# First part of a hybrid decoder step: gate projection tile by tile, logarithms by chunk, another order of loads and norms

**Profile.** The page is one execution under the profiler, slowest core; times in us unless marked ns, Lnnn a source line. Parts: engine busy times, 40 slices in busy tenths (PEclk is TensorE's granted clock), DMA queues, the critical chain, the costliest instruction groups (busy, mean ns, idle before and its releaser), DMA issues.

```text
span 1817.1 us, 26424 instructions; the slowest of 8 cores (1811.2 to 1817.1 us)
## 1 busy us (share of the span) xinstructions
PE 1766.8 (97%) x9845; PEld 941.5 (52%) x9940; DVE 786.9 (43%) x1215; ACT 505.7 (28%) x935; POOL 134.2 (7%) x139
## 2 busy tenths in 40 slices
PE   5999999999999999999999999999999999999997
PEld 3465545544544556555555556565656565644443
DVE  6655525825523511242415150515051505158886
ACT  5645335645621410000000000000000000007787
POOL 1001221222000000000000000000000000000000
PEclk9999999999999999999999999999999999999999
DMA  9951497276564272534334352534344342567432
GB/s 255 233 142 36 155 216 140 37 145 96 173 160 66 41 127 47 85 55 72 69 63 77 54 86 47 87 53 76 64 68 72 60 81 48 95 116 142 97 86 93
DMA packets 66772, 177.91 MB, mean 98 GB/s; under 512 B 27476, under 2 KB 28884, under 8 KB 62808
## 3 DMA queue, kind: packets, MB, share of 16 engines
q0 software_dynamic: 28960, 108.60, 36.6%
q1 hardware_dynamic: 37400, 67.10, 11.7%
q10 hardware_dynamic: 288, 0.52, 0.1%
HBM read 259.90 MB, written 18.87 MB: 153 GB/s over the span
## 4 chain that ended last, share of the span: by engine, by line
PE 92%; DMA 2%; DVE 2%; issue 1%; ACT 1%; SPq 0%; DVEq 0%; ACTq 0%; POOLq 0%
PE pf L282 89%; DMA arena<-xp 2%; PE pf L287 1%; DMA arena<-w_k 1%; DVE arena L1836 1%; PE pf L462 0%; PE pf L390 0%; PE pf L450 0%; SPq L2424 0%; PE pf L520 0%; PE pf L342 0%; DVE arena L1707 0%; PE pf L483 0%; DVE arena L1914 0%; PE pf L484 0%
## 5 line engine op out<-in xcount | busy, mean ns | idle before, releaser
L282 PE MATMUL pf<-arena 128*128 128x512 bf16 (+2 forms) x8809 | 1690.8, 353 | 14.1 <-DVE arena L1796 4.0
L282 PEld LDWEIGHTS pf<-arena 128*128 128x128 bf16 x8904 | 866.6, 98 | 812.2 <-issue 26.9
L1826 DVE TENSOR_TENSOR arena<-pf,arena 128x384 bf16<-128x384 f32 x132 | 73.6, 558 | 606.9 <-PE pf L282 606.9
L1126 ACT ACTIVATE arena<-pf 128x384 bf16<-128x384 f32 x132 | 64.8, 491 | 894.4 <-PE pf L282 894.4
L1836 DVE TENSOR_TENSOR arena<-pf,arena 128x512 f32<-128x512 f32 x396 | 271.6, 691 | 64.4 <-DVE arena L1836 51.6
L2293 POOL DMA_DIRECT2D arena<-w_f x44 | 31.0, 704 | 677.0 <-PE pf L282 648.0
L287 PE MATMUL pf<-arena 128*128 128x128 bf16 x556 | 42.4, 230 | 20.2 <-DVE arena L1484 9.8
L287 PEld LDWEIGHTS pf<-arena 128*128 128x128 bf16 x556 | 36.9, 103 | 29.3 <-issue 23.8
L1484 DVE SCALAR_TENSOR_TENSOR arena<-arena 128x2048 bf16<-128x2048 f32 x17 | 39.9, 2349 | 19.4 <-ACT arena L868 19.4
L1796 DVE TENSOR_TENSOR arena<-pf,arena 128x512 f32<-128x512 f32 x36 | 24.5, 689 | 51.9 <-PE pf L282 51.9
L2336 POOL TENSOR_TENSOR arena<-arena 128x1024 f32<-128x1024 f32 x16 | 30.5, 1906 | 135.2 <-ACT arena L973 135.2
(11 more groups left out here) (169 smaller groups left out, 822.3 us busy)
## 6 DMA issues: line engine op xcount, KB each, us to landing
arena<-w_f POOLq DMA_DIRECT2D x44, 1024.0 KB, 12.7
arena<-w_f POOLq DMA_DIRECT2D x11, 2048.0 KB, 16.1
arena<-xm SPq DMA_DIRECT2D x18, 1024.0 KB, 11.8
arena<-w_tok POOLq DMA_DIRECT2D x8, 2048.0 KB, 24.7
arena<-xp SPq DMA_DIRECT2D x8, 1024.0 KB, 18.9
arena<-st SPq DMA_DIRECT2D x16, 512.0 KB, 5.6
sso<-arena SPq DMA_DIRECT2D x16, 512.0 KB, 3.3
arena<-w_out POOLq DMA_DIRECT2D x4, 2048.0 KB, 22.2
```

The source lines that it names most:

```text
L282: mm = nc.tensor.matmul(o, lhsT=lhs(k), rhs=rhs(k), start=k == 0, stop=k == nk - 1)
L1126: nc.scalar.activation(out=m.sg[q % 2][:, 0:n], in_=src[:, 0:n], func=AF.Silu).then_inc(s.act_sg.mark(u, c, gi, drains=("f1", u, c, gi, 0) ...
L1826: nc.vector.tensor_tensor(out=m.hT[fb % 2][:, j, t0 * 128:t1 * 128], in0=src[:, 0:n], in1=m.sg[q % 2][:, 0:n], op=ALU.mult).then_inc(s.dve ...
```

**Starting point.**

| | before |
|---|---|
| time, median of 3 runs | 1816.98 us (1815.76 to 1817.99) |
| profiled execution: its time, and its span on the slowest core | 1818.12 us, 1817.1 us |
| TensorE matmul busy | 1766.8 us, 97% of the span |
| VectorE, ScalarE, GpSimd busy | 786.9, 505.7, 134.2 us |
| mean granted TensorE clock, by core | 0.993 to 0.997 of full speed |
| HBM | 259.90 MB read, 18.87 MB written |

**Reference program.**

```python
a = rmsnorm(h, g_mix)
z = a @ w_in                              # columns q | k | v | r | alow | u | vg
log_a = log_sigmoid(alow @ w_a2 + b_a) / 16
# recurrence per head, in chunks:
S_new = exp(b_last) * S + (kb * exp(b_last - b)).T @ vb      # b = cumsum(log_a)
o = o_inter + masked_att @ vb
h = h + concatenate([o, m]) @ w_out       # m: the spatial gate's result
f = rmsnorm(h, g_ffn)
```

**Change tried.** In `p1` and `p0` the gate and the first key block are computed tile by tile (128 columns each) as soon as one tile is transposed, in place of all four tiles at once (512 columns). The order of TensorE's calls in the first part is another. The logarithm is taken for each of four chunks behind its exponential, in place of one for the group. ScalarE takes the first half of the transposed copies of prior tiles 2 to 7; VectorE takes the copies of the gain rows. VectorE's and ScalarE's lists are reordered: the norms of the prior tiles stand earlier, those of the main tiles later, between the copies of `state_u`. The three small loads move from SyncE to ScalarE's queue; the key weights are loaded one or two tiles earlier; the main tiles from the third on wait until the second value weight has landed. Some PSUM banks are dealt out anew, and `ss` moves. Near the middle of the kernel, the sums of output tiles 0 and 1 stand earlier in VectorE's list.

```diff
-    "gm": (0, 1, 2, 3), "S": (4, 5), "U": (0, 1, 2, 3),
-    ("al", "p1"): 4, ("la", "p1"): (5, 0, 1, 2), ("k", "p1"): (3, 4, 5, 0),
-    ("al", "p0"): 1, ("la", "p0"): (2, 3, 4, 5), ("k", "p0"): (0, 1, 2, 3),
+    ("al", "p1"): 4, ("la", "p1"): (0, 1, 2, 4), ("k", "p1"): (3, 5, 0, 2),
+    ("al", "p0"): 4, ("la", "p0"): (4, 6, 7, 4), ("k", "p0"): (1, 3, 5, 0),
...
+    def pieces(o, lhs, g, ts):
+        for t in ts:
+            i = t - TILES[g][0]
+            normed(g, t)
+            for k in range(16):
+                mm = nc.tensor.matmul(o[:, 128 * i:128 * i + 128], lhsT=lhs(k), rhs=m.apT[:, PREV_SLOT[g] + i, k, :],
+                                      start=k == 0, stop=k == 15)
+        return mm
+    def alow_of(g, *ts):
...
+        mm = pieces(ps.ap[BANK["al", g]], lambda k: m.walow4[:, k, :], g, ts)
...
+    def keys_of(g, c, *ts):
...
+        mm = pieces(ps.ap[BANK["k", g][c]], lambda k: m.Wc[0][:, c, k, :], g, ts)
...
TensorE:
     gain_rows()
-    for t in (4, 5, 6, 7):
-        x_tr("p", t, 0, 1)
-    alow("p1")
+    x_tr("p", 4, 0, 1)
+    x_tr("p", 5, 0, 1)
+    alow_of("p1", 4)
+    x_tr("p", 6, 0, 1)
+    alow_of("p1", 5)
+    x_tr("p", 7, 0, 1)
+    alow_of("p1", 6)
+    alow_of("p1", 7)
+    keys_of("p1", 0, 4, 5, 6, 7)
     x_tr("p", 0, 0, 1)
-    keys("p1", 0)
-    x_tr("p", 1, 0, 1)
     decay("p1")
     keys("p1", 1)
+    alow_of("p0", 0)
+    keys_of("p0", 0, 0)
+    x_tr("p", 1, 0, 1)
+    alow_of("p0", 1)
+    keys_of("p0", 0, 1)
+    keys("p1", 2)
+    kd_tr("p1", 0)
     x_tr("p", 2, 0, 1)
-    keys("p1", 2)
+    alow_of("p0", 2)
+    keys_of("p0", 0, 2)
     x_tr("p", 3, 0, 1)
+    alow_of("p0", 3)
     keys("p1", 3)
-    alow("p0")
-    kd_tr("p1", 0)
+    keys_of("p0", 0, 3)
     decay("p0")
-    keys("p0", 0)
     kd_tr("p1", 1)
     keys("p0", 1, 2, 3)
     kd_tr("p0", 0)
-    x_tr("m", 8, 0)
     kd_tr("p0", 1)
     state_u(0, 1, 2, 3, 4, 5, 6, 7)
-    x_tr("m", 8, 1)
+    x_tr("m", 8, 0, 1)
     x_tr("m", 0, 0, 1)
ScalarE:
+    def log(g, *cs):
+        for c in cs:
+            log_a(g, c)
+            act.wait_ge(s.act_dec, s.act_dec.at("e", g, c))
+            nc.scalar.activation(out=m.la[:, c, :], in_=m.la[:, c, :], func=AF.Ln, bias=1.0).then_inc(
+                s.act_dec.mark("la", g, c), 1)
...
-    gain_rows()
-    stats("p", 0, 1, 2, 3, 4, 5)
+    stats("p", 0, 1)
+    xt_prev(4)
+    stats("p", 2)
+    xt_prev(5)
+    stats("p", 3)
+    xt_prev(6)
+    stats("p", 4)
+    xt_prev(7)
     alow("p1")
-    stats("p", 6, 7)
-    for c in range(4):
-        log_a("p1", c)
-    log_b("p1")
+    stats("p", 5)
+    log("p1", 0, 1, 2, 3)
+    stats("p", 6)
+    ek_prev("p1", 0, 1)
+    stats("p", 7)
+    ek_prev("p1", 2, 3)
...
VectorE:
+    gain_rows()
     norm("p", 0, 1)
...
-    norm("p", 4, 5)
+    norm("p", 4)
     xt_prev(0)
+    norm("p", 5)
+    scan("p1", 0, 1)
+    xt_prev(1)
+    scan("p1", 2, 3)
+    suffix("p1")
     norm("p", 6)
-    xt_prev(1)
+    decayed_keys("p1", 0, 1)
     norm("p", 7)
...
-    norm("m", 0)
-    decayed_keys("p1", 0, 1, 2, 3)
+    decayed_keys("p1", 2, 3)
     scan("p0", 0, 1, 2, 3)
     suffix("p0")
-    norm("m", 1, 2)
     decayed_keys("p0", 0, 1, 2, 3)
-    norm("m", 3)
+    norm("m", 0, 1)
...
     for t in range(1, NT):
+        if t == 8:
+            add_o(0, 0, 1)
         mixed(t)
         if t + 2 < 8:
             bias_v(t + 2)
         mix_out(t - 1)
+    add_o(1, 0, 1)
     mix_out(8)
-    for t in range(8):
+    for t in range(2, 8):
         add_o(t, 0, 1)
GpSimd:
     identity()
+    load_keys(0, 0)
     gate_rows()
     masks()
-    load_keys(0, 1)
-    load_keys(1, 3)
-    load_keys(2, 5)
-    load_keys(3, 6)
+    load_keys(1, 2)
+    load_keys(2, 4)
+    load_keys(3, 5)
SyncE:
-    load(m.grow[0:128:32, :], d.g_mix.rearrange("(c n) -> c n", c=4), s.ld_grow.mark(by=16))
-    load(m.walow, d.w_al, s.ld_walow.mark(by=16))
-    for n in range(7):
+    for n in range(8):
         x_prev(n)
-    load(m.wa2b, d.w_a2b, s.ld_wa2b.mark(by=16))
-    x_prev(7)
-    for n in range(NT):
+    x_main(0)
+    x_main(1)
+
+    used(s.ld_w[2], "v", 1)
+    for n in range(2, NT):
         x_main(n)
```

More of the change, by code:

```diff
@@ L141, in memory @@
     m.x = [at(k, [128, D], F32) for k in (157.84375, 165.84375, 120, 128, 88, 96, 104, 112)]
-    m.ss = [at(173.84375 + i / 32, [128, 2], F32) for i in range(4)]
+    m.ss = [at(182 + i / 32, [128, 2], F32) for i in range(4)]
     m.xnP = at(0, [128, 8, D], BF16)
@@ L310, in x_tr, with normed @@
                 ps.mark("xt", kind, t, hf), 1)
-    def normed(g):
-        for t in TILES[g]:
+    def normed(g, *ts):
+        for t in ts or TILES[g]:
             if g in ("p1", "p0"):
+                if t > 1:
+                    pe.wait_ge(s.act_xt, s.act_xt.at("p", t, 0))
                 pe.wait_ge(s.dve_xt, s.dve_xt.at("p", t, 1))
@@ L327, in by_tile @@
         return bank[:, 0:128 * len(TILES[g])].rearrange("p (t j) -> p t j", j=128)
+    def pieces(o, lhs, g, ts):
[7 more added lines that the diff above has]
+    def alow_of(g, *ts):
+        if ts[0] == TILES[g][0]:
+            take(BANK["al", g], "al", g)
+            pe.wait_ge(s.pool_init, s.pool_init.at("walow4"))
+        mm = pieces(ps.ap[BANK["al", g]], lambda k: m.walow4[:, k, :], g, ts)
+        if ts[-1] == TILES[g][-1]:
+            mm.then_inc(ps.mark("al", g), 1)
+    def keys_of(g, c, *ts):
+        if ts[0] == TILES[g][0]:
+            take(BANK["k", g][c], "k", g, c)
+            pe.wait_ge(s.ld_wk[c], s.ld_wk[c].at())
+        mm = pieces(ps.ap[BANK["k", g][c]], lambda k: m.Wc[0][:, c, k, :], g, ts)
+        if ts[-1] == TILES[g][-1]:
+            mm.then_inc(ps.mark("k", g, c), 1)
     def alow(g):
@@ L818, in pe_program, with act_program @@
     gate(8, 0, 1, 3, 2)
-def act_program(nc, m, s, ps):
+def act_program(nc, m, d, s, ps):
     act = Stream(nc.scalar)
@@ L831, in used @@
         act.wait_ge(sig, sig.at(*key))
-    def gain_rows():
-        for c in range(4):
-            src = bank("gm", c)
-            nc.scalar.copy(out=m.gmix[:, c * 512:(c + 1) * 512], in_=src[:]).then_inc(
-                s.act_gm.mark(c, drains=("gm", c)), 1)
     def square(kind, n):
@@ L897, in log_b, with ek_prev @@
             s.act_dec.mark("la", g), 1)
-    def ek_prev(g):
+    def ek_prev(g, *cs):
         bias = m.pcol[:, 0:4] if g == "p1" else m.pcol[:, 4:8]
         act.wait_ge(s.dve_dec, s.dve_dec.at("pcol", g))
-        for c in range(4):
+        for c in cs:
             if g == "p0":
@@ L941, in ut_copy, with xt_prev @@
         nc.scalar.copy(out=m.UT[:, d % 4, :], in_=src[:]).then_inc(s.act_ut.mark(d, drains=("U", d)), 1)
+    def xt_prev(t):
+        src = bank("xt", "p", t, 0)[:].bitcast(BF16)
+        nc.scalar.copy(out=m.apT[:, (t + 4) % 8, 0:8, :], in_=src.rearrange("p (k t) -> p k t", k=8)).then_inc(
+            s.act_xt.mark("p", t, 0, drains=("xt", "p", t, 0)), 1)
     def xt_copy(*ts):
@@ L1204, in last_scale @@
             s.st_yl[db].mark(8, db, by=16), 16)
+    nc.scalar.dma_start(out=m.grow[0:128:32, :], in_=d.g_mix.rearrange("(c n) -> c n", c=4)).then_inc(s.ld_grow.mark(by=16), 16)
+    nc.scalar.dma_start(out=m.walow, in_=d.w_al).then_inc(s.ld_walow.mark(by=16), 16)
+    nc.scalar.dma_start(out=m.wa2b, in_=d.w_a2b).then_inc(s.ld_wa2b.mark(by=16), 16)
     act.wait_ge(s.dve_init, s.dve_init.at("pcol"))
     nc.scalar.activation(out=m.pcol[:, 0:1], in_=m.pcol[:, 0:1], func=AF.Exp).then_inc(s.act_gm.mark("table"), 1)
-    gain_rows()
-    stats("p", 0, 1, 2, 3, 4, 5)
-    alow("p1")
-    stats("p", 6, 7)
-    for c in range(4):
-        log_a("p1", c)
-    log_b("p1")
-    stats("m", 0)
[L1217 to L1227, removed]
+    stats("p", 0, 1)
[6 more added lines that the diff above has]
+    xt_prev(7)
+    alow("p1")
+    stats("p", 5)
[4 more added lines that the diff above has]
+    ek_prev("p1", 2, 3)
+    kd_copy("p1", 0)
+    xt_prev(2)
+    xt_prev(3)
+    alow("p0")
+    log("p0", 0, 1, 2, 3)
+    kd_copy("p1", 1)
+    stats("m", 0)
+    ek_prev("p0", 0, 1, 2, 3)
     kd_copy("p0", 0)
     kd_copy("p0", 1)
-    xt_copy(8)
+    stats("m", 1)
     ut_copy(0)
     ut_copy(2)
-    stats("m", 4, 5)
+    xt_copy(8)
     xt_copy(0)
@@ L1236, in act_program @@
     ut_copy(6)
-    stats("m", 6)
[L1238 to L1243, removed]
+    stats("m", 2)
+    ut_copy(8)
+    stats("m", 3)
+    ut_copy(10)
+    stats("m", 4)
+    ut_copy(12)
+    stats("m", 5)
+    ut_copy(14)
+    stats("m", 6)
     xt_copy(1)
     alow("s")
+    stats("m", 7)
     xt_copy(2)
@@ L1250, in act_program @@
     xt_copy(3)
+    stats("m", 8)
     e_sample()
@@ L1473, in fill, with gain_rows @@
         nc.vector.memset(ap, value).then_inc(s.dve_init.mark(key), 1)
+    def gain_rows():
+        for c in range(4):
+            src = bank("gm", c)
+            nc.vector.tensor_copy(out=m.gmix[:, c * 512:(c + 1) * 512], in_=src[:]).then_inc(
+                s.dve_init.mark("gm", c, drains=("gm", c)), 1)
     def norm(kind, *ns):
@@ L1481, in norm @@
```

(43 more changed lines are left out.)

**Effect.** The edit hardly moved the run time (+0.28%).

The changed kernel takes 1822.8 us (median of 9 runs) against 1817.2 us before. The ratio to before is 1.0028, 95% interval 1.0016 to 1.0040: the change makes the kernel slower, by some 5 us. The profiled execution spans 1820.7 us on its slowest core against 1817.1 us.

The account below looks back on a forecast made before the run. TensorE was taken as the limit nearly throughout, short of data only in the first part, where loads hold it. Some 10 us gained there and 2 us from the output sums gave 1817 - 12 = 1805 us, range 1798 to 1812.

Parts of the forecast that it names:

- the first key block starts only at 51.27 us: First part: loads delay the first key block until then; about 14 us of work behind it could move earlier.
- 22 us of work and 14 us of state products behind the last tile: First part: key blocks, expansion and state products after the last prior tile's norm at 50 us end at 86 against 97.
- Data in by 46 us: First part: eight token tiles and four half-size key blocks, about 10 MB at 250 GB/s, land by about 46 us.
- The last tile normed at about 50 us: First part: the last prior tile, in at about 46 us, is normed at about 50 us.
- the lists would not fit everywhere: First part: the order of the other engines' lists will not fit everywhere, so the gain is some 10 us.
- Pieces of 128 columns cost about as much as one block of 512: First part, TensorE: narrow pieces add little cost, as 8 transposes of that width take 0.46 us.
- The output sums save 2 us: Farther on, matmuls idle 4.0 us behind the output sums; moving the sums may save 2 us of that.
- The other side: From 135 us: late second value weight, main tiles and queries' weights stall TensorE, about 1824 us; chance of slower 0.08.

**Why the prediction was wrong.**

The prediction was 1805 us, a gain of 12: 10 from the first part and 2 from the output sums. The kernel takes 1822.1 us (1822.8 as the median of all nine runs), 4.9 more than before. The main cause: the rebuilt first part brought three new delays, 11.3 us together (1822.1 us with all three, 1810.8 with all undone), and the moved sums gave back only 6.7 of it (1817.2 to 1810.5 us when moved alone).

The first delay, by a little the largest, is one of order. The lists of ScalarE, VectorE and TensorE put work of the first group of prior tiles (the eight token tiles ahead of the core's own; the work is exponentials, scans, scaled and turned keys) ahead of the squares, norms and transposes of the last prior tiles, and each engine works strictly in order. The last prior tile is transposed at 60.7 us in place of 49.5 (medians of cores), though its data is there at 44 us. Moving that work behind the last tiles took 4.0 us off the changed kernel (1818.1 us). The norms of the main tiles, put late, cost 2.8 us (1819.3 us when they were put earlier). Two PSUM banks needed again too soon, by the second group's expansion and by the turned keys behind it, cost 3.6 us (1814.4 to 1810.8 us when another bank was dealt and the turned keys came one key block later, with the other two delays undone). With all loads put back as before, the last prior tile was transposed at 59.7 us and the sample products began at 168.7, as in the changed kernel: the order of the loads is not the cause.

- *The step that failed: "the first key block starts only at 51.27 us", and so some 14 us of work could be moved ahead of it.* That was read from the chain of waits, which shows only the work that the end hangs on. TensorE's own timeline of the kernel before shows that the block at 51.27 us was the fourth:

```profile
35.93 3.62 PE L282 MATMUL pf<-arena 128*128 128x512 bf16 x16
...
41.44 3.63 PE L282 MATMUL pf<-arena 128*128 128x512 bf16 x16
...
45.80 3.62 PE L282 MATMUL pf<-arena 128*128 128x512 bf16 x16
49.25 1.06 PE L287 MATMUL pf<-arena 128*128 128x128 bf16 x16
51.27 7.07 PE L282 MATMUL pf<-arena 128*128 128x512 bf16 x32 [0.97 <-DMA arena<-w_k]
```

  The gate, the expansion and three key blocks already ran before it, in the time that the prediction held to be free. From 35 to 45 us TensorE was busy 10.00 of 10 us, and at 51.27 us it had waited 0.97 us for the key weights, not 14. The change removes no products, so it can only fill idle time, and from 29 to 97 us TensorE stood idle 4.4 us in all; the lower granted clock (0.89 from 60 to 90 us) cost by my estimate 3 us more. With all three delays undone, the transposes of the first main tile, which follow the state products, began at 94.2 us against 94.4 before (medians of cores), and the kernel took 1810.8 us, as much as the kernel before with only the sums moved (1810.5 us): the 10 us did not show.
- *22 us of work and 14 us of state products behind the last tile, hence 86 in place of 97 us.* Too small: in the changed kernel 49 us passed from the norm of the last tile at 54.4 us to the end of the state products at 103.4. With the three delays undone the last tile was normed at 50.4 us, as forecast, and the state products still ended only at 96.4 us on that core. In place of 22 us there were some 24 us of work and 4.9 us of waiting for ScalarE and VectorE, which the sum put at nothing; the state products took 16.8 us there, where the granted clock was 0.77 from 75 to 90 us, and 13.6 in the changed kernel, where it was 1.00 from 90 to 110.
- *Data in by 46 us.* Right: in the changed kernel the last prior tile is in at 44 us and, on the same core, the last key weights land at about 44 us, where they landed at about 51 before. But that was not the limit.
- *The last tile normed at about 50 us.* Wrong: at 54.4 us, and TensorE reached it only at 59.5 us. ScalarE's square of it began at 49.34 us, behind exponentials that had waited 3.55 us for VectorE's scans. The Trainium skill, page "TensorE: Matmul & The Clock Gate", section "Architectural detail: the array is 16× 32×32, not 1× 128×128", calls the queues of ScalarE and VectorE strictly first in, first out; the trace agrees, since a square whose data was there at 44.3 us began 5 us later, behind these exponentials. That the lists would not fit everywhere was said, but priced at about 1 us (97 - 86 is 11, the forecast gain 10), where the three delays cost 11.3 us.
- *Pieces of 128 columns cost about as much as one block of 512.* Right, within 8%: 32 pieces, 4096 columns, ran in 1.95 us where the clock was full, and a block of 16 matmuls, 8192 columns, in 3.62 us.
- *The output sums save 2 us.* Right in sign, and mis-sized: moved alone they took the kernel from 1817.2 to 1810.5 us. The 4.05 us of waiting all went, and with it the slow clock behind it, in which 32 matmuls took 9.91 us in place of 7.07.
- *The other side: the second value weight starts late, and main tiles and queries' weights behind it.* The second value weight was issued later (54.9 us against 46.5) but was in at 75 us, earlier than before (93 us), so the first half of it cost nothing. The second half did: the queries' weights were issued at 125 us in place of 101, because the norm that frees their place stood late in VectorE's list, and TensorE waited 2.3 us for them. The 1824 us named for this case lie near the measured time, but by luck: with the norms put earlier the kernel gained only 2.8 us, and the rest of the loss came by other ways.

What stays open: 1.7 us of lateness at the first sample products (158.5 against 156.8 us) are left in the kernel with the three delays undone, and no run tells what they are; the time does not show them.

**What to carry to other kernels.**

A chain of waits shows the last link, not what ran beside it: before counting work as movable to an earlier time, read the busy engine's own timeline in that stretch and count the idle time that there is to fill. Where the engines work through lists in order, work of a finished group put ahead of the preparation of the next tile delays that tile on every engine that it passes; keep the preparation of the bottleneck's next input first. And where a short burst of matmuls is read out by another engine, do not deal its PSUM banks again within the burst or right behind it: here that brought waits of 0.83 and 1.43 us in and behind an expansion that ran in 1.14 us without them.

**What the hardware showed that was not expected.**

- A gap cost twice. After 4.05 us of idle time TensorE's next 32 matmuls of 512 columns took 9.91 us in place of 7.07, and the mean granted clock was 0.83 of full from 500 to 520 us; with the gap gone, both went. The Trainium skill, page "TensorE: Matmul & The Clock Gate", section "Wait — 56ns, not 53.3ns?", gives 215.7 ns a matmul of 512 columns at 2.4 GHz and 426.7 ns at 1.2 GHz; the 7.07 us are 221 ns each, which agrees with the upper level, and 9.91 us (310 ns each) lie between the two.
- The same in the first part: the changed kernel's scattered waits of 1 to 2 us between 45 and 60 us went with a mean granted clock of 0.80, and 32 pieces of 128 columns took 3.57 us in place of 1.95. Dealing another PSUM bank and moving the turned keys took out waits of 0.82 and 1.59 us and gave 3.6 us of time, more than the waits themselves. The clock accounts for part of it at most: behind the waits 48 matmuls took 12.94 us (270 ns each), and without them 32 took 7.07 us (221 ns each), but then the clock fell later, to a mean of 0.77 from 75 to 90 us, and the state products took 16.8 us, where they took 13.8 before the edit (slowest cores). What makes up the rest stays open.
